# A scan tile's own products, moved from behind the units to behind the next transposes

### Which function is being tuned?

```python
y_diag = jnp.einsum('bcgls,bgecls,bcsgep->bclgep', cb, decay, xdt)
...
y_off = jnp.einsum('bclgn,bcgepn,bgecl->bclgep', cm, prev, jnp.exp(a_cum))
y = (y_diag + y_off).reshape(bsz, lp, SSM_GROUPS, SSM_HPG, SSM_HEAD_DIM)[:, SSD_PAD:]
y = y + xg * d_skip...
...
y_b = rmsnorm(y_b * jax.nn.silu(b_z), ssm_norm_g)
...
y = jnp.concatenate([y_a, y_b, y_c], axis=-1)
return jnp.einsum('blm,md->bld', y, w_out.astype(y.dtype))
```

### What was edited?

In rounds 4 to 7 the own products of tile n-1 no longer follow the round's fourth unit. Those of tiles 3, 4 and 5 now come in the next round, behind the first group of transposes of the tile after them; those of tile 6 come in round 7, behind the first transposes of tile 7, which follow the sixth unit and the transposes of the gate `z0_t`. `finish_y` moves on VectorE in the same way, behind the `expand` that reads these transposes. Rounds 1 to 3 and the last tile are as they were.

```diff
+N_UNITS_FROM = 4
...
             turn(n - 1, 0)
+            if n > N_UNITS_FROM:
+                own_y(n - 2)
             if n == N_B - 1:
                 eng.wait_ge(*short_free_after("cz"))
                 turn_gate("cz_t", g_tok[0])
...
-                if i == (1 if t[0] in HALO else 3):
+                if t[0] in HALO and i == 1:
                     own_y(n - 1)
                 if n == N_B - 1:
                     if i == 5:
                         eng.wait_ge(*short_free_after("z0"))
                         turn_gate("z0_t", g_tok[1])
                         turn(n, 0)
+                        own_y(n - 1)
...
             expand(n - 1, 0)
+            if n > N_UNITS_FROM:
+                finish_y(n - 2)
...
-                if i == (1 if t[0] in HALO else 3):
+                if t[0] in HALO and i == 1:
                     finish_y(n - 1)
...
         split_until(x + 8)
         expand(n, 0)
+        finish_y(n - 1)
         split_until(OUT0)
         expand(n, 1)
```

### Where does the old version spend its time?

One profiled execution on the slowest core, in us unless ns is written; L12 is line 12 of the kernel. 1 busy time (PEld: TensorE's weight loads), 2 busy tenths in 40 slices (PEclk: granted clock), 3 DMA queues, 4 the chain that ended last, 5 costly groups with the idle time before them and its releaser, 6 DMA issues.

```text
span 265.7 us, 4378 instructions; the slowest of 8 cores (264.5 to 265.7 us)
## 1 busy us (share of the span) xinstructions
PE 253.8 (96%) x1685; PEld 234.6 (88%) x1685; DVE 220.8 (83%) x449; ACT 134.7 (51%) x200; POOL 22.3 (8%) x30
## 2 busy tenths in 40 slices
PE   6599899999999999999999999999999999999991
PEld 6479688999999999999999988998997998887881
DVE  1597976998899977898598899979987849989983
ACT  2696462772697540301213345144386267678943
POOL 3034340000000000000000000000000000012603
PEclk9799999999999999999999999999999999999997
DMA  5999623305520571254067048038115507999932
GB/s 79 327 332 329 240 84 100 137 2 158 168 71 1 158 185 54 52 190 158 0 176 221 1 114 247 36 88 263 47 33 164 200 5 173 297 306 323 297 108 79
DMA packets 11508, 39.87 MB, mean 150 GB/s; under 512 B 1248, under 2 KB 1504, under 8 KB 11488
## 3 DMA queue, kind: packets, MB, share of 16 engines
q1 hardware_dynamic: 11488, 39.60, 48.7%
HBM read 39.07 MB, written 0.52 MB: 149 GB/s over the span
## 4 chain that ended last, share of the span: by engine, by line
PE 75%; DVE 16%; DMA 3%; ACT 3%; issue 1%; SPq 1%; DVEq 0%
PE ps L714 13%; PE ps L686 12%; PE ps L685 11%; PE ps L684 11%; PE ps L880 5%; DVE w_lo L1043 4%; PE ps L728 4%; PE ps L729 3%; PE ps L730 3%; DVE h_lo L1051 3%; DMA x_in<-x_chunk 3%; PE ps L866 3%; DVE x_in L1061 2%; ACT x_in L442 2%; DVE x_in L1058 2%
## 5 line engine op out<-in xcount | busy, mean ns | idle before, releaser
L684 PE MATMUL ps<-h_hi,w_hi 128*128 128x346 f32 (+4 forms) x240 | 80.3, 334 | 0.1
L686 PE MATMUL ps<-h_hi,w_lo 128*128 128x346 f32 (+4 forms) x240 | 77.7, 324 | 0.0
L685 PE MATMUL ps<-h_lo,w_hi 128*128 128x346 f32 (+4 forms) x240 | 77.6, 324 | 0.0
L1043 DVE TENSOR_TENSOR w_lo<-w_raw,w_hi 128x1024 fp32r<-128x1024 f32 x42 | 50.8, 1231 | 4.3 <-ACT w_hi L425 4.3
L684 PEld LDWEIGHTS ps<-h_hi,w_hi 128*128 128x128 f32 x240 | 45.7, 191 | 1.9 <-issue 1.2
L685 PEld LDWEIGHTS ps<-h_lo,w_hi 128*128 128x128 f32 x240 | 45.8, 191 | 0.3
L686 PEld LDWEIGHTS ps<-h_hi,w_lo 128*128 128x128 f32 x240 | 45.7, 190 | 0.4
L425 ACT ACTIVATE w_hi<-w_raw 128x1024 fp32r<-128x1024 f32 x42 | 41.9, 1046 | 0.2 <-DMA w_raw<-w_tiles 0.2
L499 ACT ACTIVATE xs<-xr,prm 128x694 f32<-128x694 f32 (+1 forms) x16 | 13.1, 820 | 54.4 <-DVE xr L1083 54.4
L714 PE MATMUL ps<-h_own,w_raw 128*128 128x130 f32 (+2 forms) x288 | 37.3, 285 | 0.0
L714 PEld LDWEIGHTS ps<-h_own,w_raw 128*128 128x128 f32 x288 | 35.8, 190 | 0.0
(11 more groups left out here) (180 smaller groups left out, 350.2 us busy)
## 6 DMA issues: line engine op xcount, KB each, us to landing
w_raw<-w_tiles SPq DMA_DIRECT2D x60, 512.0 KB, 5.0
x_in<-x_chunk SPq DMA_DIRECT2D x2, 940.0 KB, 14.2
x_in<-x_chunk SPq DMA_DIRECT2D x2, 684.0 KB, 9.9
w_raw<-w_tiles SPq DMA_DIRECT2D x4, 256.0 KB, 8.1
more_raw<-w_tiles SPq DMA_DIRECT2D x2, 512.0 KB, 7.9
x_in<-x_chunk SPq DMA_DIRECT2D x2, 456.0 KB, 8.0
pg<-post_g SPq DMA_DIRECT2D x1, 512.0 KB, 8.6
x_tm<-x_own SPq DMA_DIRECT2D x1, 512.0 KB, 9.5
```

Of the source, the lines that this page charges most:

```text
L684: mm(dst, hi, h_hi[:, k, a:a + w], start=(k == 0), stop=False)
L685: mm(dst, hi, h_lo[:, k, a:a + w], start=False, stop=False)
L686: last = mm(dst, lo, h_hi[:, k, a:a + w], start=False, stop=(k == KD - 1))
L1043: eng.tensor_tensor(halves("lo", s), halves("raw", s), halves("hi", s).bitcast(F32), ALU.subtract).then_inc(wlo_dve, 1)
```

### What were the times without the change?

| | |
|---|---|
| time, median of 3 runs | 267.74 us (267.57 to 268.05) |
| the profiled execution's own time | 267.46 us |
| its span on the slowest core | 265.7 us |
| TensorE (PE) busy | 253.8 us, 96% |
| VectorE (DVE) busy | 220.8 us, 83% |
| ScalarE (ACT) busy | 134.7 us, 51% |
| shares of the chain that ended last | PE 75%, DVE 16%, DMA 3%, ACT 3% |

### What was predicted before the run?

The prediction took TensorE as the bound from 131 to 233 us and VectorE from 233.50 us on. Zero for rounds four to six and a 0.4 us wait in round seven gave 267.7 + 0.4 = 268.1 us, range 267.4 to 268.6.

### Did it help?

Run time stayed within half a per cent, up by 0.35%.

| | before | changed |
|---|---|---|
| time, median of all 8 executions of each | 267.81 us | 268.94 us |
| ratio of the times | | 1.0035 (95% interval 1.0024 to 1.0046) |
| profiled execution's own time | 267.46 us | 268.49 us |
| its span on the slowest core | 265.7 us | 266.8 us |
| start of the first unit of round 4 to the start of VectorE's second `expand` of tile seven, eight cores | 77.87 to 77.91 us | 78.51 to 78.57 us |

By the ratio the change costs 0.0035 x 267.8 = 0.94 us (0.64 to 1.23).

A forecast was written before the change was run, and what follows sets the result against it.

The forecast's parts named there:

- a new wait of 0.3 to 0.6 us, I take 0.4: Round seven, TensorE at the gate's transposes: arriving 0.3 us before ScalarE's gate of z0 ends, plus wake-up; 0.4 us later.
- The sum for rounds four to six is zero: Rounds four to six: moving the products of tiles three to five and their finishing changes the time by zero.
- a group of products costs 0.79 us wherever it stands: TensorE: a group costs 0.37 + 0.42 = 0.79 us among halo or unit products; nothing expected from other neighbours.
- The strongest way to a faster kernel: TensorE: beside transposes four groups save 0.2 us each, 0.8 us, less the 0.4 wait: 267.3 us; faster 0.15.
- VectorE gains nothing in round six: VectorE's 1.41 us wait at 205.60 us goes, but it waits later for TensorE and ScalarE anyway.
- VectorE's idle time in front of that `expand` of tile seven gives no cushion: VectorE's idle 0.80 us is spent waiting for tile seven's last transposes, so their 0.4 us delay reaches the end.
- most likely within 0.2%: Whole kernel: time within 0.2% of before, chance 0.57, against slower 0.28 and faster 0.15.

### Why was the prediction wrong: the wait was the right one, its size was taken too small?

- **The main cause.** In round seven tile six's own products (0.79 us on TensorE) were moved from ahead of the gate's transposes to behind them, and TensorE then waited for ScalarE's gate of z0. Moved alone, they made the stretch from the first unit of round 4 to VectorE's second `expand` of tile seven 78.50 us long against 77.88 us before; the whole change made it 78.54 us. With the products put ahead of the transposes again, everything else as changed, the kernel took 1.0003 of the time before (0.9994 to 1.0012); with ScalarE's gate run ahead of tile seven's SiLU instead, 1.0004 (0.9991 to 1.0018), against 1.0035 (1.0024 to 1.0046) for the change.

- **The step that failed: "a new wait of 0.3 to 0.6 us, I take 0.4".** With its products gone from ahead of the gate's transposes, TensorE was to arrive 0.3 us before ScalarE's gate ended. The wait was the right one, but this term of the sum was too small: with tile six alone moved the loss is 0.61 us. The prediction read TensorE's arrival from the chain of waits, which has the gate's transposes at 229.36 us. But TensorE's own timeline has them starting earlier, in the same execution of the kernel before:

```profile
228.97 0.39 PE L730 MATMUL ps<-w_hi,h_lo 128*128 128x512 f32 x1
229.20 0.60 PE L737 MATMUL ps<-ident,g_tok 128*128 128x128 f32 x4
```

  The chain lays back-to-back products end to end, 0.16 us behind their own starts. The products of tile six taken out, TensorE would have arrived at 229.20 - 0.79 = 228.41 us; ScalarE's gate ended at 228.86 us, 0.45 us later, not 0.3. The start behind it comes on top, 0.14 us (the gate ended at 229.14 us in the changed kernel, the transposes started at 229.28 us). 0.45 + 0.14 = 0.59 us, against 0.61 us measured; the second transpose, which then starts 0.14 us behind the first in place of 0.11, holds the rest. The Trainium skill, "Perfetto Trace Analysis", section "Tensor Engine Instruction (MATMUL, LD_WEIGHTS)", says that the profiler's end of a matmul is estimated from its size and not observed; the traces agree, as products that start 0.23 us apart are each shown 0.39 to 0.40 us long.

- **"The sum for rounds four to six is zero", that is, moving the products of tiles three to five costs nothing.** Nearly. With tiles three to five moved and tile six at its old place the stretch was 77.89 to 77.94 us, 0.03 us longer. One place where it can come from is round six, where TensorE, again 0.79 us earlier, met the end of ScalarE's SiLU of tile five at 185.87 us; before, that SiLU had ended 0.83 us ahead of the transposes. Changed kernel, core 1:

```profile
184.79 1.08 ACT L507 ACTIVATE xs<-xs 128x1040 f32<-128x1040 f32 x1 [1.82 <-DVE xs L1104]
185.92 0.65 PE L869 MATMUL ps<-ident,xs 128*114 128x128 f32 x4
```

  In the chain these transposes counted 0.51 us instead of 0.44. It looks like the same mechanism with 0.03 to 0.07 us to pay in place of 0.61, but no run moved the products of one of these tiles alone.

- **That a group of products costs 0.79 us wherever it stands.** Right. Behind transposes the chain of the changed kernel shows 0.37 + 0.42 us, as between halo tiles and between units before. The strongest way to a faster kernel, that the group gets cheaper beside transposes and takes 0.8 us off, did not happen.

- **That VectorE gains nothing in round six, where it no longer waits for tile five's products.** Right. Its 1.41 us of idle time ahead of finishing tile five went, and 1.07 us for ScalarE and 0.55 us for TensorE came in the same round.

- **That VectorE's idle time in front of that `expand` of tile seven gives no cushion.** Right. It grew from 0.80 to 1.09 us while that `expand` came later, and from there to the last eviction of the output all eight cores took 26.63 to 26.67 us, against 26.63 to 26.65 us before. What was lost at the gate reached the end. The chain does not stay on VectorE, though: from 252.4 us on it runs mostly through TensorE's products of the output.

- **The forecast of 268.1 us, range 267.4 to 268.6 us, most likely within 0.2%.** Too low: the median is 268.94 us, and 267.81 us times the ratio of 1.0035 is 268.75 us, above the range as well. The traces account for 0.66 us of the 0.94 us, 0.61 from tile six and the rest from rounds four to six. That lies inside the interval of the ratio (0.64 to 1.23 us), at its lower end; what the measured 0.94 us holds beyond 0.66 us was not traced to the change. All of it can be scatter. The kernel before itself, timed again beside the experiments, had a mean of 268.07 us in 31 executions, against 267.75 us in the seven beside the change. And the first unit of round 4, up to which the kernels are the same, began between 154.4 and 155.6 us on the cores of the kernel before and between 154.3 and 156.1 us on those of the changed one, and the slowest core counts.

### What carries over to other kernels?

Work that an engine has to do anyway, placed ahead of an instruction that waits for another engine, hides that wait even where the profile shows no idle time; before it is moved, its length has to be set against the distance between the other engine's end and this engine's arrival (here 0.79 us against a gate that ended 0.34 us before the transposes started). Read that distance from the starts in the engines' timelines, not from the chain of waits, and take off the restart: 0.34 - 0.14 = 0.20 us was the slack, and 0.79 - 0.20 = 0.59 us the loss to expect. If the work must move, bring the awaited result forward too: running ScalarE's gate ahead of tile seven's SiLU (ScalarE's idle 2.02 us stood right there) took the whole loss back, and putting the products ahead of the gate's transposes did so as well.

### What did the runs show of the hardware?

A TensorE that stood and waited for ScalarE's gate began to load it as weights 0.11 us after the end of the activation and started the first transpose 0.14 us after it, on all eight cores of the changed kernel and of the one with tile six alone moved. The load of the kernel before and of the changed one, core 1:

```profile
228.97 0.58 PEld L737 LDWEIGHTS ps<-ident,g_tok 128*128 128x128 f32 x4
229.25 0.42 PEld L740 LDWEIGHTS ps<-ident,g_tok 128*128 128x128 f32 x4 [0.84 <-ACT g_tok L544]
```

In the kernel before too this load starts 0.11 to 0.12 us after the gate's end (228.86 us), on all eight cores, no later than where TensorE stood and waited. So the first instruction that reads the gate had no slack left even there. The 0.20 us of slack lay behind the load: the transposes followed it by 0.23 us before, as TensorE was still busy with the product in front, and by 0.03 us in the changed kernel. The 0.14 us is not the price of every wait: in round six the transposes of tile five started 0.05 us after the end of the SiLU that they read.

The end of the kernel is less steady than its middle. In the profiled execution of the kernel with ScalarE's gate ahead of the SiLU, one core of eight, core 4, waited 2.62 us for the last weight tile:

```profile
251.37 2.17 ACT L428 ACTIVATE w_hi<-w_raw 128x1024 fp32r<-128x1024 f32 x2
256.16 1.06 ACT L428 ACTIVATE w_hi<-w_raw 128x1024 fp32r<-128x1024 f32 x1 [2.62 <-DMA w_raw<-w_tiles]
```

It needed 28.27 us from VectorE's second `expand` of tile seven to the start of the last eviction instead of the 26.63 to 26.66 us of the seven others, and had the longest span, 267.4 us against 264.9 to 266.1 us. With tile six at its old place and the other tiles moved, core 2 waited 3.42 us and took 27.68 us. In the kernel before, whose cores waited up to 0.76 us there, it never lengthened this stretch. What counted was when the wait ended: with tile six alone moved one core waited 2.39 us, until 21.14 us after that `expand`, and took 26.66 us; the two slow cores had waited until 22.76 and 22.15 us after it. So times of single executions scatter by more than the 0.66 us that was looked for, and the stretch between two fixed instructions, the same to 0.06 us on eight cores, told the kernels apart where the times did not.
